# A decoder block on eight cores: softmax logits computed once and drained with their maximum, probabilities transposed by DMA, the differential heads' maps combined on VectorE

## The diff under test

- The second product, its 18-row bias operand, the maxima's transposes and the DMAs of the maxima go. The one product that is left has queries on the partitions. A row of it (128 queries, up to 2048 keys) is made in one or two pieces of up to 1024 columns, in bank pairs 0, 1 and 2, 3.
- VectorE drains each piece to SBUF in float32, negated, and takes its running minimum in the same instruction (`accum_out`). ScalarE exponentiates the whole row from SBUF with scale -1 and the minimum as its bias.
- One DMA from SyncE's queue transposes each row's bf16 probabilities to keys on the partitions (512 such DMAs in all, of 1 to 16 blocks of 128x128); the outputs of the groups are transposed by DMA too, where TensorE and ScalarE did it.
- Both maps of a tile now accumulate in one bank, beside each other. For a differential head VectorE scales the second map's sum into SBUF and adds the first's, scaled; before, it wrote the first map and later added the second.
- The bias rows for groups 1 to 7 are loaded from GpSimd's queue, no longer SyncE's. Two loads of merge and output weights stand later, since the probabilities take their room. The order of each engine's steps comes from a list scheduler that now models all five engines.

```diff
--- before.py
+++ after.py
@@ -16,10 +16,8 @@
...
+NTILES = 128
+NPIECES = 384
+PIECES_PER_GROUP = 48
+S_SLOTS = {"large": 2, "small": 3}
+PROB_SLOTS = {"large": 3, "small": 3}
+PT_SLOTS = {"large": 3, "small": 2}
...
+def tile_order(first, g):
+
+    if first and g == 0:
+        return list(range(16))
+    if g == 7:
+        return [qt for i in range(8) for qt in (15 - i, 7 - i)]
+    return [qt for i in range(8) for qt in (i, 8 + i)]
+
...
+    def rank(self, eng, kind, t, step, start):
+        if eng == "pe":
+            return {"s": 5, "p": 4, "gate": 6, "nt": 7, "proj": 3}[kind]
+        if eng == "dve":
+            return {"fr": 6, "fifo": 7, "nd": 8, "hs": 0.5, "lam": 0.4, "d": 3}[kind]
+        if eng == "act":
+            if kind == "fifo" and start - t > self.AGE:
+                return 9
+            return {"x": 6, "fb": 3, "fifo": 4, "na": 8.5}[kind]
+        return -t
+
...
     dYG = [ar.alloc("dYG", [128, 2, 128], F32) for _ in range(2)]
-    merge_end = ar.mark()
+    dUT = [ar.alloc("dUT", [128, 128], F32) for _ in range(2)]
+    rlam = [ar.alloc("rlam", [128, 1], F32) for _ in range(2)]
     YG = [ar.alloc("yg", [128, 16, 128], BF16) for _ in range(2)]
     pairsum = ar.alloc("pairsum", [65, 8, 72], BF16)
     gsub = ar.alloc("gsub", [128, 128], F32)
...
+    woT = ar.alloc("woT", [128, 8, D], BF16)
...
+        def logits(seq, pi):
+            plan = PLAN[seq]
+            r, pc = plan.pieces[pi]
+            g, a, qt = r.g, r.a, r.qt
+            gp = NPIECES * seq + pi
+            q, kx = QK[g % 2][a], QK[g % 2][2 + a]
+            if r.starts_group and pc == 0:
+                bias_landed(e, seq, g)
+                if seq == 0 and g == 0:
+                    e.wait_ge(s_negtri, 16)
+            if r.new_chunk and pc == 0:
+                emptied(e, seq, ("q", g, qt // 4))
+                emptied(e, seq, ("k", g, qt // 4))
+            if r.new_mask and pc == 0:
+                emptied(e, seq, ("gm", g, a, qt // 4))
+            if seq >= 1 and pi < 2:
+                down_read(e, seq, 13 + pi)
+            k0, k1 = 1024 * pc, min(1024 * (pc + 1), r.width)
+            for c0 in range(k0, k1, 512):
+                c1 = min(c0 + 512, k1)
+                bank = 2 * (pi % 2) + (c0 - k0) // 512
+                diagonal = c1 == r.width
+                ins = e.matmul(ps[:, bank, 0:c1 - c0], lhsT=q[0:80, qt * 128:(qt + 1) * 128],
+                               rhs=kx[0:80, c0:c1], start=True, stop=not diagonal)
+                if c0 == k0 and gp >= 2:
+                    ins._wait_ge(s_drn, gp - 1)
+                if diagonal:
+                    ins = e.matmul(ps[:, bank, c1 - c0 - 128:c1 - c0], lhsT=negtri[:], rhs=ident[:],
+                                   start=False, stop=True)
+            ins.then_inc(s_log, 1)
+
+        def weighted_sum(seq, i):
+            plan = PLAN[seq]
+            r = plan.rows[i]
+            g, a = r.g, r.a
+            acc = ps[:, 4 + r.tile % 2, :]
+            v0, w = (0, 129) if is_diff(g) else ((0, 65), (65, 65))[a]
+            c0 = a * (129 if is_diff(g) else 65)
+            if r.new_chunk:
+                emptied(e, seq, ("v", g, r.qt // 4))
+            if r.starts_group and g < 2:
+                e.wait_ge(s_vv1, 4 * seq + (1 if g == 0 else 2))
+            if a == 0 and r.tile >= 2:
+                bank_read(e, seq, r.tile - 2)
+            elif a == 0 and seq >= 1:
+                down_read(e, seq, 15)
+            for kt in range(r.qt + 1):
+                ins = e.matmul(acc[:, c0:c0 + w], lhsT=PT[r.cls][r.pt_slot][:, kt, :], rhs=VV[g % 2][:, kt, v0:v0 + w],
+                               start=(a == 0 and kt == 0), stop=(a == 1 and kt == r.qt), skip_group_check=True)
+                if kt == 0:
+                    ins._wait_ge(*row_transposed(seq, i))
             ins.then_inc(s_pv, 1)
...
+        def exponentials(seq, i):
+            r = PLAN[seq].rows[i]
+            if r.prev_prob is not None:
+                e.wait_ge(*row_transposed(seq, r.prev_prob))
+            ins = e.activation(out=PROB[r.cls][r.prob_slot][:, 0:r.width], in_=SROW[r.cls][r.s_slot][:, 0:r.width],
+                               func=AF.Exp, scale=-1.0, bias=NM[:, r.i % 16, r.npieces - 1:r.npieces])
+            ins._wait_ge(s_drn, NPIECES * seq + r.first_piece + r.npieces)
+            ins.then_inc(s_exp, 1)
...
+        def drain(seq, pi):
+            plan = PLAN[seq]
+            r, pc = plan.pieces[pi]
+            gp = NPIECES * seq + pi
+            w = min(1024, r.width - 1024 * pc)
+            dst = SROW[r.cls][r.s_slot]
+            if pc == 0 and r.prev_s is not None:
+                e.wait_ge(s_exp, NROWS * seq + r.prev_s + 1)
+            elif pc == 0 and seq == 0:
+                e.wait_ge(s_rs, 15)
+            elif pc == 0 and dst is SROW_B:
+                stored(e, s_ys, seq - 1, 14)
+                stored(e, s_ys, seq - 1, 15)
+            if pc == 1:
+                e.wait_ge(s_log, gp + 1)
+            ins = e.tensor_scalar(out=dst[:, 1024 * pc:1024 * pc + w],
+                                  in0=ps[:, 2 * (pi % 2):2 * (pi % 2) + 2, :].rearrange("p b n -> p (b n)")[:, 0:w],
+                                  scalar1=-1.0, scalar2=None if pc == 0 else NM[:, r.i % 16, 0:1],
+                                  op0=ALU.mult, op1=ALU.min, accum_out=NM[:, r.i % 16, pc:pc + 1])
+            if pc == 0:
+                ins._wait_ge(s_log, gp + 1)
+            else:
+                ins._wait_ge(s_drn, gp)
+            ins.then_inc(s_drn, 1)
+
+        def reciprocals(seq, tile):
+            acc = ps[:, 4 + tile % 2, :]
+            ins = e.reciprocal(out=rl[tile % 4][:], in_=acc[:, 0:130:129])
+            ins._wait_ge(s_pv, NROWS * seq + 2 * tile + 2)
             ins.then_inc(s_rl, 1)
-            if not is_diff(g):
...
+        def block_tile(seq, tile):
+            g, pos = divmod(tile, 16)
+            acc = ps[:, 4 + tile % 2, :]
+            if pos == 0 and g >= 3:
+                y_moved(e, seq, g - 2)
+            ins = e.tensor_tensor(out=YG[g % 2][:, PLAN[seq].qts[g][pos], :].rearrange("p (m d) -> p m d", m=2),
+                                  in0=acc[:, 1:129].rearrange("p (m d) -> p m d", m=2),
+                                  in1=rl[tile % 4][:].unsqueeze(2).to_broadcast([128, 2, 64]), op=ALU.mult)
+            ins._wait_ge(s_rl, NTILES * seq + tile + 1)
+            ins.then_inc(s_bfin, 1)
+
+        def diff_tile(seq, tile):
+            n = tiles_before(seq, tile, True)
+            if n == 0:
+                e.wait_ge(s_lam, 3)
+            if n >= 8:
+                e.wait_ge(s_dy, n // 2 - 3)
+            acc = ps[:, 4 + tile % 2, :]
+            r = rl[tile % 4]
+            ins = e.tensor_scalar(out=rlam[n % 2][:], in0=r[:, 1:2], scalar1=neglam[:, 0:1], scalar2=None,
+                                  op0=ALU.mult)
+            ins._wait_ge(s_rl, NTILES * seq + tile + 1)
+            ins.then_inc(s_dw, 1)
+            ins = e.tensor_scalar(out=dUT[n % 2][:], in0=acc[:, 130:258], scalar1=rlam[n % 2][:, 0:1], scalar2=None,
+                                  op0=ALU.mult)
+            ins._wait_ge(s_dw, n + 1)
+            ins.then_inc(s_dut, 1)
+            ins = e.scalar_tensor_tensor(out=dY[:, n % 8, :], in0=acc[:, 1:129], scalar=r[:, 0:1],
+                                         in1=dUT[n % 2][:], op0=ALU.mult, op1=ALU.add)
+            ins._wait_ge(s_dut, n + 1)
+            ins.then_inc(s_dfin, 1)
 
         first_constants()
...
+        def transpose_row(seq, i):
+            r = PLAN[seq].rows[i]
+            gr = NROWS * seq + i
+            n = r.qt + 1
+            if r.prev_pt is not None:
+                e.wait_ge(s_pv, NROWS * seq + r.prev_pt + 1)
+            e.wait_ge(s_exp, gr + 1)
+            e.dma_start(out=PT[r.cls][r.pt_slot][:, 0:n, :], in_=PROB[r.cls][r.prob_slot][:, 0:r.width],
+                        transpose=True).then_inc(s_ptr[gr % 8], 16)
+
+        def y_out(seq, g, b):
+            need = PLAN[seq].y_ready(g, b)
+            if is_diff(g):
+                e.wait_ge(s_dy, 32 * seq + 8 * (g // 2) + need // 2 + 1)
+            else:
+                e.wait_ge(s_bfin, 64 * seq + 16 * (g // 2) + need + 1)
+            out = REG[1 - seq % 2][:, head_slot(g), b * 512:(b + 1) * 512].rearrange("p (t q) -> p t q", t=4)
+            e.dma_start(out=out, in_=YG[g % 2][:, 4 * b:4 * b + 4, :].rearrange("p t d -> p (t d)"),
+                        transpose=True).then_inc(s_yT[g % 2], 16)
 
```

More of the change, by code:

```diff
@@ new lines, with __init__, make_rows @@
+class Row:
+    def __init__(self, i, tile, g, qt, a, first_piece):
+        self.i, self.tile, self.g, self.qt, self.a = i, tile, g, qt, a
+        self.width = 128 * (qt + 1)
+        self.first_piece = first_piece
+        self.npieces = 1 if qt < 8 else 2
+        self.cls = "small" if qt < 8 else "large"
+        self.starts_group = False
+        self.new_chunk = False
+        self.new_mask = False
+def make_rows(first):
```

(186 more changed lines are left out.)

822 lines of the change are left out of this document (326 added, 496 removed).

## The computation

```python
# MoBA: each query keeps its own 256-block and the top 3 past blocks
lp = jnp.einsum('bhcd,bhcnkd->bhcnk', qc, kg).astype(jnp.float32) * scale
lp = lp - sl * (tq[:, None, None] - s_pos).astype(jnp.float32)
...
p = jax.nn.softmax(jnp.concatenate([lp, lo], axis=-1), axis=-1).astype(v.dtype)
...
# differential heads
logits = jnp.einsum('bhqd,bhkd->bhqk', qc, kc).astype(jnp.float32) * scale + bias[None]
return jax.nn.softmax(jnp.where(causal, logits, NEG), axis=-1)
...
a = probs(q1, k1) - lam * probs(q2, k2)
return jnp.einsum('bhqk,bhke->bhqe', a.astype(v.dtype), v)
...
yb = rms_norm(yb, diff_subln_g[l], SUBLN_EPS) * (1.0 - lam_init)
```

## The kernel as it stood

| what | us |
|---|---|
| time, median of three runs | 2814.38 |
| lowest and highest of them | 2676.49, 3047.1 |
| profiled execution, span of its slowest core | 2676.8 |
| spans of the other cores in it | 2653.4 to 2670.7 |
| PE busy | 2570.4 (96%) |
| DVE busy | 1481.6 (55%) |
| ACT busy | 1394.4 (52%) |
| POOL busy | 280.3 (10%) |

### Its profile

The page is one execution under the profiler, slowest core; times in us unless marked ns, Lnnn a source line. Parts: engine busy times, 40 slices in busy tenths (PEclk is TensorE's granted clock), DMA queues, the critical chain, the costliest instruction groups (busy, mean ns, idle before and its releaser), DMA issues.

```text
span 2676.8 us, 48904 instructions; the slowest of 8 cores (2653.4 to 2676.8 us)
## 1 busy us (share of the span) xinstructions
PE 2570.4 (96%) x19360; PEld 1484.9 (55%) x19360; DVE 1481.6 (55%) x2890; ACT 1394.4 (52%) x2894; POOL 280.3 (10%) x366
## 2 busy tenths in 40 slices
PE   5999999998999999999989999999999999999998
PEld 3567777775444444444446677777654444444444
DVE  5888888785336532233257888887733383122112
ACT  5567878786225653244217878787752283112111
POOL 1010101110110011011001111020201001100100
PEclk9899999998999999999999999999889999999999
DMA  7111010603343998377231111132214269844532
GB/s 171 13 26 18 10 22 10 69 6 57 35 37 126 219 145 109 103 118 106 48 77 29 26 18 18 18 51 29 33 32 40 24 206 159 118 100 96 73 46 101
DMA packets 228943, 183.47 MB, mean 69 GB/s; under 512 B 107818, under 2 KB 198444, under 8 KB 228716
## 3 DMA queue, kind: packets, MB, share of 16 engines
q0 software_dynamic: 199712, 87.05, 28.4%
q1 hardware_dynamic: 29004, 93.29, 11.0%
HBM read 233.52 MB, written 33.55 MB: 100 GB/s over the span
## 4 chain that ended last, share of the span: by engine, by line
PE 83%; DVE 7%; DMA 6%; issue 2%; ACT 2%; SPq 0%; POOL 0%; DVEq 0%; ACTq 0%; POOLq 0%
PE ps L1087 22%; PE ps L1102 11%; PE ps L1024 8%; PE ps L911 8%; PE ps L973 8%; PE ps L848 8%; PE ps L877 6%; PE ps L1041 4%; PE ps L922 4%; DVE pmax L1376 3%; DMA qk<-mrow 1%; DMA xin<-x 1%; DMA wsl<-w_in 1%; DMA wgu<-w_up 1%; PE ps L853 1%
## 5 line engine op out<-in xcount | busy, mean ns | idle before, releaser
L1376 DVE TENSOR_REDUCE pmax<-ps 128x1 f32<-128x512 f32 (+3 forms) x1280 | 725.3, 606 | 228.8 <-PE ps L973 121.4
L1197 ACT ACTIVATE pbf<-ps 128x512 bf16<-128x512 f32 (+1 forms) x1152 | 608.3, 579 | 206.8 <-PE ps L848 147.8
L1087 PE MATMUL ps<-reg,wgu 128*128 128x512 bf16 x2816 | 612.4, 379 | 2.7 <-DMA wgu<-w_up 2.7
L1087 PEld LDWEIGHTS ps<-reg,wgu 128*128 128x128 bf16 x2816 | 274.3, 98 | 329.9 <-issue 4.2
L848 PE MATMUL ps<-qk,qk 82*128 82x256 bf16 (+1 forms) x2304 | 436.2, 276 | 18.0 <-DMA qk<-mrow 18.0
L973 PE MATMUL ps<-qk,qk 80*128 80x512 bf16 (+3 forms) x1280 | 427.6, 358 | 13.4 <-DVE pmax L1376 7.0
L877 PE MATMUL ps<-vv,pbf 128*128 128x129 bf16 (+1 forms) x4352 | 376.2, 210 | 5.8 <-ACT pbf L1197 3.5
L877 PEld LDWEIGHTS ps<-vv,pbf 128*128 128x128 bf16 x4352 | 293.1, 100 | 115.2 <-ACT pbf L1197 26.8
L1522 DVE TENSOR_TENSOR actT<-ps,sg 128x512 bf16<-128x512 f32 x176 | 121.7, 692 | 411.3 <-PE ps L1087 395.4
L1102 PE MATMUL ps<-Wd,actT 128*128 128x512 bf16 x1408 | 309.3, 379 | 3.9 <-DVE actT L1522 3.9
L1261 ACT ACTIVATE sg<-ps 128x512 f32<-128x512 f32 x176 | 105.2, 597 | 373.7 <-PE ps L1087 373.5
(11 more groups left out here) (114 smaller groups left out, 2564.5 us busy)
## 6 DMA issues: line engine op xcount, KB each, us to landing
xin<-x SPq DMA_DIRECT2D x51, 512.0 KB, 5.0
wgu<-w_gate POOLq DMA_DIRECT2D x44, 512.0 KB, 8.3
wgu<-w_up POOLq DMA_DIRECT2D x44, 512.0 KB, 10.9
x1s<-tst SPq DMA_DIRECT2D x32, 512.0 KB, 3.2
xin<-x1s SPq DMA_DIRECT2D x32, 512.0 KB, 4.7
y<-tst SPq DMA_DIRECT2D x32, 512.0 KB, 2.9
wsl<-w_in POOLq DMA_DIRECT2D x48, 256.0 KB, 8.0
Wd<-w_down POOLq DMA_DIRECT2D x22, 512.0 KB, 12.6
```

The source lines that it names most:

```text
L1087: ins = e.matmul(ps[:, b0 + up, :], lhsT=wg[:, kc, w0:w0 + 128], rhs=h2T[:, kc, cs], start=(kc == 0), stop=(kc == 7))
L1197: ins = e.activation(out=PBF[us % NPB][:, 0:w], in_=ps[:, us % 3, 0:w], func=AF.Exp)
L1376: ins = e.tensor_reduce(out=pmax[a][:, qt, pc:pc + 1], in_=ps[:, bank, 0:nk], axis=AX.X, op=ALU.max)
```

## Measured

The kernel now needs 5.0% more time.

The changed kernel takes 2810.6 us (median; 2809.9 to 2814.0). Against the kernel before the ratio is 1.0504, 95% interval 1.0486 to 1.0523: it is 5% slower.

The account below looks back on a forecast made before the run. TensorE was taken to bound attention before, VectorE after: about 550 us a sequence against 580, with 10 us from the first down projection, together 75 us saved of 2677, giving 2605 us, range 2490 to 2760.

Parts of the forecast that it names:

- TensorE is the limit before, and the second logits product is worth about 145 us a sequence: Attention stages: TensorE busy 647 of 662 us; dropping the second logits product leaves it some 420 us a sequence.
- VectorE then costs 775 us for the drains and is busy 510 to 530 us in an attention stage: Attention on VectorE, the new limit: 768 drains with minima taken as 775 us, against 725 for the maxima before.
- An attention stage takes about 550 us: Each sequence's attention: VectorE's busy time plus 6% idle for longer chains in its fixed order, about 550 us against 580.
- the saving was put at 75 us: Whole kernel: shorter attention stages and the first sequence's down projection together save 75 us of 2677.
- 10 us in the first sequence's down projection: Down projection of the first sequence: it loses the early maxima, 10 us.
- All transposes take 435 us a sequence, which is under VectorE's time, and three buffers hide the latency: Probabilities' path to the product with V: 143 MB in 512 DMAs, 435 us a sequence, hidden under VectorE's time.
- The price of a transposing DMA was taken from an ordinary one of 512 KB, 3.2 us: Transposes of probabilities: priced at a plain DMA's 3.2 us for 512 KB, as no row showed a transposing one.
- The strongest way to slower: Attention: transposes at two thirds pace, 650 us a sequence, TensorE waiting each row, near 2840 us; any slowdown over 2%: 0.26.
- A lower granted clock: TensorE: a second, smaller way to slower, a lower clock where it idles; no size or chance of its own given.

## Review

### Why the prediction was wrong

The forecast was 2605 us, 2.7% faster. The kernel takes 2810.6 us, 5% slower (ratio 1.0504, 1.0486 to 1.0523).

**The main cause.** The products with V now wait for rows of probabilities that DMAs transpose, and in this order, with these buffers, the path was not hidden behind the other work: 234.5 us of TensorE's waits end with such a landing, where the product with V had waited 5.8 us before. With these DMAs taken out, the products reading the probabilities untransposed and the freed buffers given to the exponentials, the kernel took 2551 to 2560 us (ratio 0.9545); with them it takes 2810 us. So they cost about 255 us and turn a gain of 4.5% into a loss of 5%. Four runs, by their ratio to the kernel before, take the loss apart:

| the probabilities go to the products | ratio | the second sequence's attention |
|---|---|---|
| with no DMA at all | 0.9545 | 529 us |
| by ordinary DMAs of the same bytes | 0.9785 | 554 us |
| by these, with the queue held about as long as by transposing ones | 1.0061 | 594 us |
| by transposing DMAs (the change) | 1.0504 | 659 us |
| kernel before | 1 | 581 us |

A DMA in the path costs 2.4% of the time before, its long issue 2.8%, and the transposing transfer 4.4%. The first includes the smaller number of probability buffers. The last includes the meetings with the weight loads: with these cut to an eighth the changed kernel took 2748 instead of 2810 us. The steps are what each addition cost in this order, not shares that hold in any order. The last one may contain some issue time too, since SyncE issued for 964 us with the transposing DMAs, for 808 us in the run that imitates them and for 335 us with the ordinary ones alone. If each us of issue costs what it did between the last two, 75 us for 473, these 156 us are 25 of the last step's 114 us (an estimate; it supposes that the cost grows evenly). With transposing DMAs that moved only half of each row's blocks the kernel took 2690 to 2703 us (ratio 1.0054), but there the issues fell too, to 761 us.

**Step by step.**

- *TensorE is the limit before, and the second logits product is worth about 145 us a sequence.* Right in kind. Without the transposing DMAs TensorE stops being the limit: it was busy 456 of 529 us at a granted clock of 0.89, where it had been busy 552 of 581 us at 0.96. Its busy time fell by 96 us, less than the 145 forecast, at a lower clock. VectorE, forecast as the new limit, was busy 462 of those 529 us, so neither engine was full.
- *VectorE then costs 775 us for the drains and is busy 510 to 530 us in an attention stage.* The cost of the drains was right, the busy time too high. The 768 drains took 376.0 + 208.6 + 64.3 + 64.3 us in the four groups of the trace, 713 us, and each minimum one `DVE_READ_ACCUMULATOR` of 83 ns, 64 us: 777 us. The durations of all of VectorE's instructions in the second sequence's attention add up to 516 us, as forecast, but they partly overlap, and it was busy 466 us.
- *An attention stage takes about 550 us.* This held for the kernel without the transposing DMAs (529 us) and with ordinary ones (554 us). The drains, the fixed order and the combination of the differential maps are cleared by that. Two small terms: the saving was put at 75 us, where its parts, 30 us for each of two stages and 10 us in the first sequence's down projection, add up to 70; and the stretch between the two attention stages fell from 735 to 730 us, 5 us in place of 10.
- *All transposes take 435 us a sequence, which is under VectorE's time, and three buffers hide the latency.* This step failed. The size of the transfers was not far off: in the 600 us from 100 to 700 us their packets fill 418 us of the 16 engines. But the step set the path's throughput against VectorE's and dropped the rest. First, it had no term for the issue: a transposing DMA holds SyncE's queue for 1372 ns (median), an ordinary one for 465 ns, and all of them, with the 64 of the outputs, for 964 us, 482 us a sequence, in the order of the rows, each after its exponential. Secondly, a row then needs 3.6 us to land (median), up to 14.3 us, and each row goes from TensorE to VectorE, ScalarE, SyncE, the DMA and back to TensorE. With a queue that issues for 0.73 of the stage and a DMA share of 0.83, a late row delays the rows behind it, and TensorE, in its fixed order, stands: 234.5 us of its waits end with such a landing. "Busy for less than the stage" didn't mean "hidden".
- *The price of a transposing DMA was taken from an ordinary one of 512 KB, 3.2 us.* The two are not alike. For the same 240 MB the hardware queue moved 633,580 packets instead of 133,868 and took 41.7% of the engines' time instead of 26.8%. Undisturbed, a row of 512 KB landed 4.2 us after its issue began when transposed and 2.9 us when not (the least of 32 each). The Trainium skill says in "Advanced Engine Details and Errata", section "X-Bar Transpose (TRN2)", that transposing DMAs are as fast as regular ones. The runs here don't agree for transfers inside SBUF of 32 to 512 KB: with ordinary DMAs in their place the kernel was 190 us faster, and the DMA share in attention was 0.55 instead of 0.83.
- *The strongest way to slower was a transposing DMA at two thirds of the pace, ending near 2840 us.* Its outcome came, 659 us in the second attention and a kernel of 2810.6 us, and it had been held too unlikely. Its mechanism came only in part: the transfers filled the engines for about as long as forecast, not for 650 us, and the waits came from the issue, the landing and the order of the rows. That the time is so near is in part luck.
- *A lower granted clock.* It came, 0.83 in the second attention instead of 0.96. It fell where TensorE stood waiting: from 445 to 465 us TensorE was busy 16.8 us at 0.91, from 465 to 485 us, beside a weight load, 10.6 us at 0.74. With filler products of zeros the clock rose to 0.88 and the kernel took 2845 to 2849 us, 35 us more. How much of the 255 us the clock carries was not isolated. For the same products TensorE was busy 487 us with the transposing DMAs and 456 us without, so an estimate is 31 of the 130 us between the two attention stages.

**What stays open.** Whether deeper buffers, another order on SyncE, or two maps in one DMA would hide the path was not tried, and the run without the DMAs had more buffers too. Nor was the transfer of a transposing DMA measured without its issue: the 4.4% is the difference of two runs.

### What to carry to other kernels

A DMA put between two engines that hand each other work is a station of its own, with an issue time, a queue and a landing. Before taking it for hidden, add up the issue time of all DMAs of that queue, and the time of one item around the whole loop against the buffers; here a queue busy 482 of 659 us and DMA engines with a share of 0.83 were enough to hold up everything. The price of a transposing DMA is to be measured on one, not read from an ordinary DMA of the same bytes. And look at what else uses the DMA engines in that stage: with the weight loads there cut to an eighth, the changed kernel took 62 us less (one run).

### What the runs showed of the hardware

- A transposing DMA inside SBUF held SyncE's queue for at least 1.13 us (median 1.37) where an ordinary one took 0.46, and longer with more blocks (at least 1.13 us with one, 1.70 us with 16) and where the DMA engines were full: the longest issue, 9.8 us, began at 1525 us, and the DMA share from 1521 to 1536 us was 1.32. Undisturbed, one block of 128x128 landed 2.2 us after the issue began, and 16 blocks 4.2 us after (the least of 32 each), so about 0.13 us a block. The Trainium skill, "VectorE: DVE Perf Modes", section "The three transpose paths", puts a 128x128 transpose by DMA at 1309 ns; by this trace the wait for one block is longer, 2.2 us from issue to landing.
- For the same bytes the transposing DMAs made nearly five times the packets, 633,580 against 133,868 on the hardware queue. From 400 to 700 us 144,441 of this queue's 148,857 packets in the changed kernel were of 256 bytes.
- A VectorE instruction with `accum_out` is followed by a `DVE_READ_ACCUMULATOR` of 83 ns, less than half of ScalarE's 188 ns; a drain of 1024 columns took 1.22 us, and the next one can begin before a drain and its read have ended: one drain ended at 505.20 us, and the next had begun at 505.12 us.
